# An encoder step with sparse attention and a mixture of experts: the filler products ahead of the experts' loop are taken out

**Profile.** How to read it: one execution, slowest core, us unless ns; L and a number is a source line. 1 busy time by engine, 2 the same in 40 slices (tenths; PEclk the granted TensorE clock), 3 DMA queues, 4 the chain that set the end, 5 groups by cost and what they waited for, 6 DMA issues and landing times.

```text
span 1101.9 us, 13984 instructions
## 1 busy us (share of the span) xinstructions
PE 1048.7 (95%) x5284; PEld 430.7 (39%) x5285; DVE 393.9 (36%) x697; ACT 238.7 (22%) x475; POOL 15.7 (1%) x29
## 2 busy tenths in 40 slices
PE   8989999999999999999999999999999999999996
PEld 7765453333333333333333333333333333333332
DVE  7873357322233222222233333323223223222226
ACT  3334113222221111222122222222112112212112
POOL 1003000000000000000000000000000000000000
PEclk9989899999999999999999999999999999999998
DMA  9750337999999999999999999999999999999992
GB/s 315 290 230 1 147 160 310 428 428 428 428 429 428 428 428 433 437 427 432 435 428 431 435 431 429 435 433 428 433 433 428 433 435 428 432 434 423 427 427 86
DMA packets 28556, 421.82 MB, mean 383 GB/s; under 512 B 5325, under 2 KB 5965, under 8 KB 11546
## 3 DMA queue, kind: packets, MB, share of 16 engines
q1 hardware_dynamic: 28346, 420.93, 90.4%
q10 hardware_dynamic: 192, 0.66, 0.2%
HBM read 420.11 MB, written 1.46 MB: 383 GB/s over the span
## 4 chain that ended last, share of the span: by engine, by line
PE 55%; DMA 34%; DVE 9%; issue 1%; ACT 1%; SPq 0%; DVEq 0%; ACTq 0%
DMA ring<-in_w_dram 34%; PE ps L928 29%; PE ps L954 10%; PE ps L646 4%; PE ps L773 3%; PE ps L991 2%; DVE area L1682 2%; PE ps L907 1%; DVE area L1660 1%; DVE area L1663 1%; DVE area L1656 1%; DVE area L1657 1%; PE ps L625 1%; PE ps L918 1%; DVE late L1442 1%
## 5 line engine op out<-in xcount | busy, mean ns | idle before, releaser
L928 PE MATMUL ps<-ring,area 128*64 128x512 f32 x1536 | 340.9, 594 | 15.9 <-DMA ring<-in_w_dram 15.9
L954 PE MATMUL ps<-ring,area 128*64 128x512 f32 x992 | 224.9, 595 | 0.0
L928 PEld LDWEIGHTS ps<-ring,area 128*64 128x64 f32 x1536 | 107.2, 137 | 225.9 <-issue 190.3
L1682 DVE TENSOR_TENSOR area<-area,ps 128x1024 f32<-128x1024 f32 (+1 forms) x96 | 116.5, 1214 | 55.5 <-PE ps L991 55.5
L1656 DVE TENSOR_SCALAR area<-ps 128x512 f32<-128x512 f32 x31 | 21.4, 692 | 272.2 <-PE ps L928 272.2
L928 PE MATMUL ps<-late,area 128*64 128x512 f32 x512 | 116.1, 595 | 0.0
L954 PEld LDWEIGHTS ps<-ring,area 128*64 128x64 f32 x992 | 67.5, 136 | 120.7 <-issue 118.3
L1289 ACT ACTIVATE area<-area 128x512 f32<-128x512 f32 x31 | 19.5, 629 | 404.4 <-DVE area L1656 404.4
L1648 DVE SCALAR_TENSOR_TENSOR y_sb<-ps,gcol,y_sb 64x512 fp32r<-64x512 f32 x62 | 46.5, 750 | 98.4 <-ACT y_sb L1250 98.0
L991 PE MATMUL ps<-y_sb,giveT 128*128 128x512 f32 x192 | 69.5, 444 | 11.8 <-DVE area L1682 11.8
L898 PE MATMUL ps<-area 128*64 128x512 bf16 x558 | 66.1, 382 | 0.0
(11 more groups left out here) (245 smaller groups left out, 663.5 us busy)
## 6 DMA issues: line engine op xcount, KB each, us to landing
ring<-in_w_dram SPq DMA_DIRECT2D x50, 4096.0 KB, 21.7
ring<-in_w_dram SPq DMA_DIRECT2D x60, 2048.0 KB, 16.4
late<-in_w_dram SPq DMA_DIRECT2D x10, 4096.0 KB, 26.7
late<-in_w_dram SPq DMA_DIRECT2D x12, 2048.0 KB, 15.2
area<-in_w_o_dram SPq DMA_DIRECT2D x1, 4096.0 KB, 14.1
area<-in_w_in_dram SPq DMA_DIRECT2D x1, 2560.0 KB, 16.7
area<-in_w_in_dram SPq DMA_DIRECT2D x1, 2336.0 KB, 9.4
area<-in_w_in_dram SPq DMA_DIRECT2D x1, 2048.0 KB, 20.7
```

Source lines behind the costliest of these rows:

```text
L928: last = mm(ps_gu[g * BLK:(g + 1) * BLK, c, :], x[:, spot(k), :], half_of(w, c, g), start=False, stop=(k == KT - 1))
L954: last = mm(ps_y[g * BLK:(g + 1) * BLK, :], hT[:, c, h, :], w2_t[:, h, c, g * 512:(g + 1) * 512], start=False, stop=(h == 1 and c == 3))
L1682: v.tensor_tensor(acc, acc, src[0:n, :, :], ALU.add).then_inc(done, 1)
```

**Timings so far.**

| | us |
|---|---|
| median of 3 runs | 1105.74 (1102.83 to 1106.24) |
| profiled execution | 1103.82 |
| its span, first to last instruction | 1101.9 |
| PE busy in the span | 1048.7 (95%) |
| DVE, ACT, POOL busy | 393.9, 238.7, 15.7 |
| mean granted clock of PE | 0.991 |
| moved by DMA | 421.82 MB, mean 383 GB/s |

**Task.**

```
h  = LN0(x)
q, k, v, q_idx, k_idx, w_idx, u = h @ w_in
score = sum over 8 heads of w_idx * relu(q_idx . k_idx)        # which keys a query keeps
keep the best 64 keys (72 for the stream), softmax over them, 8 heads of 64
pool  = (trailing means of u over 2, 4, 8, 16 rows - u) @ pool_w * pool_scale
h  = LN1(alpha * h + concat(att, pool) @ w_o)
gates = softmax over the top 4 of 32 of (h @ w_router + b_router)
m  = sum over e of gates[:, e] * (swiglu(h @ w1[e] + b1[e]) @ w2[e] + b2[e])
y  = LN2(alpha * h + m)
```

**Modification.** All `keep_warm` calls ahead of the experts' loop are taken out: before the transposes of tiles 1 and 2, at the start, before the first projection, in `attend`, and at seven places of the routing chain. The helper itself stays, and so do its two calls in the last expert. Nothing else is changed: no wait, no semaphore, no DMA.

```diff
--- before.py
+++ after.py
@@ -607,8 +607,6 @@
             def rows_to_tokT(ready):
 
                 for t, (t0, n, _) in enumerate(tiles):
-                    if t >= 1:
-                        keep_warm(3)
                     pe.wait_ge(normed, t + 1)
                     for j in range(KT):
                         last = tr(ps[:, t * 2 + j // 4 if t < 2 else 4, (j % 4) * P:(j % 4) * P + n] if t < 2 else
@@ -626,7 +624,6 @@
 
 
             pe.wait_ge(ident_ready, 1)
-            keep_warm(12)
             rows_to_tokT(tokT_ps)
 
             def project(i):
@@ -740,7 +736,6 @@
                                       probs[0:n, h * nk + c * P:h * nk + c * P + lw], ident[0:n, 0:n])
                         last.then_inc(probsT_ps, 1)
                         pe_groups[0] += 1
-                keep_warm(3, bank=2)
                 pe.wait_ge(probsT_sb, pe_groups[0])
                 pe.wait_ge(inv_ready, t + 1)
                 tr(ps[0:N_HEADS, 7, 0:n], row_inv[0:n, t, :], ident[0:n, 0:n]).then_inc(invT_ps, 1)
@@ -850,11 +845,8 @@
             mix(2, att_ks, False, True)
             route(0, 2)
             rows_to_ps(1, (4, 5))
-            keep_warm(4)
             route(1, 4).then_inc(router_ps, 1)
-            keep_warm(4)
             rows_to_ps(2, (3,))
-            keep_warm(4)
 
 
             pe.wait_ge(const_ready, 9)
@@ -884,10 +875,8 @@
                 total = mm(ps[:, 5, NE:2 * NE], ones_b[:, :], chosen_b[:, u, :],
                            start=(u == 0), stop=(u == 2))
             total.then_inc(prefix_ps, 1)
-            keep_warm(4)
             pe.wait_ge(pick_ready, 1)
             gather_first(2, True).then_inc(x_first, 1)
-            keep_warm(2)
 
             def gather_rows(one, ready, want, done, e):
 
```

**Effect.** Change in run time: +0.48%.

| | before | changed |
|---|---|---|
| median | 1104.42 us (1102.83 to 1106.24, 6 runs) | 1109.95 us (1107.99 to 1111.22, 6 runs) |
| profiled execution, span | 1103.82, 1101.9 | 1108.64, 1106.8 |
| first refill issued | 175.67 | 180.48 |
| first refill to the end of the span | 926.2 | 926.3 |
| mean granted clock | 0.991 | 0.985 |

The ratio is 1.0048, 95% interval 1.0035 to 1.0061: slower by 5.3 us of 1104.4, and clear of the 0.3% at its lower end. Forecast were 1109.5 us and a slowing of 0.34%. Of the six executions the profiled one is 1.3 us under the median: it and the fastest have a mean granted clock of 0.985, the other four 0.981 or 0.982.

What follows compares the result with a forecast made beforehand. PE up to the first refill at 175.67 us, then a weight-transfer train of fixed length, bound the kernel. 2.3 + 0.8 + 1.4 = +4.5 on 1103.8 gave 1108.3, plus 1.2: 1109.5 us; range 1104 to 1114 for 8 in 10.

Steps and rivals of the forecast that it cites:

- The bound: Expert loop: weight DMA has no hole after the first refill, so a PE delay before it reaches the end.
- Start, +2.3: First projections: PE arrives cold and loses 2.4 us at half clock, less 0.1 for fillers removed.
- Attention, +0.8: Attention tiles: half of one clock fall, +1.3 us, less 0.5 given back by tile 2's filler.
- Routing chain, +1.4: Routing to expert 0: -1.8 us waits returned, +2.4 cold expert 0, +0.8 slower gather_first and turn_x; bounds -1.8 and +3.9.
- (a): Routing chain: PE answers gates_ready at 160.81, no longer behind filler to 161.8; 0.9 us back.
- (b): Routing chain: one-hot moves earlier and the filler holding gather_first goes; 1.3 us back together with gates_ready's gain.
- (d): Routing chain's end: xT is copied by 170.91 but the last filler ends at 171.46; 0.5 us back.
- The 1.2 added for a luckier profile: Whole run: 1.2 us added, some half of the 1.9 by which the profiled run stood under the median 1105.7.
- The first (fillers only in the way): All filler places: clock does not matter, removal gives -2.4 us, so 1101.4 us; chance 0.07.
- The second (cold start only): Only the start runs cold, every later stretch holds the clock: sum 0.0, 1103.8 or 1105.7 us; chance 0.20.
- The third, a fall in every stretch: Clock falls wherever a filler goes: +8.4 us, up to +11, value 1113 us; chance 0.20.
- The fourth (slack in the transfer train): Expert loop: delay stays ahead of it because DMA has slack; 0 to 1 us, 1104.5 us; chance 0.05.

Runs made afterwards that it cites:

- forty fillers: 40 more filler products straight ahead of expert 0, behind all other fillers, added to the kernel before; 1112.77 us, ratio 1.0075.
- the three edits together: Kernel before with shorter routing-chain fillers and tile 2's out, nine more fillers at 62 to 65 us, mix(1, pool) moved inside attend(2); 1098.99 us, ratio 0.9959.

**Why the prediction was right.**

**The bound.** Right, and shown by delays of four kinds: the first refill came 1.8 (start alone), 2.95 (routing chain alone), 9.6 (forty fillers) and 4.8 us later (the changed kernel), and the span grew by 2.9, 3.9, 9.3 and 4.9. The end follows the refill, but only to about 1 us, which is not small beside the terms below.

**Start, +2.3.** Right. +2.57 in the profile. The 0.1 that PE was to get back did not come: the projection started at 16.07 again, 0.09 behind DVE. The cold transposes cost nothing, as said (1.95 and 1.97 us for 1.16, hidden). Alone the term measured 1.7 by the time, and 2.9 in its profile at the end of the first 32 records.

**Attention, +0.8.** In the profile +1.27 - 0.46 = +0.81. That is luck: the sum had half of a fall of 2.6, and what came was a whole one that cost 1.27, since it ended before the dense projections. Alone the fillers of attention are worth 3.4 us, four times the term. The step that failed is "The kernel before keeps the clock through the same stretches with the filler, which is a third of their work at most, so I take half of one fall": the filler was what held it. Without tile 0's three products all three profiled kernels lose it, 8 of 12 executions have the longer times, and a low stretch can last 13.7 us, twice the longest I had rows for.

**Routing chain, +1.4.** +3.97 in the profile and +3.95 in that of the routing chain alone, just over the upper bound of 3.9; by the time 2.3 alone (3.1 by the medians). This term was mis-sized by 2.5 us: the gain by the queue was over-rated and the cold work under-rated. The sign that was named for it, an interval from the first router record of tile 1 to the first up product that is shorter or equal, failed: it is 17.5 us (157.63 to 175.15) for 15.1. The one-hot is answered sooner, but the clock fell at 157.7 already, so the router's products of tile 1, which I had at full speed, took 3.54 for 1.96. Of the 1.3 promised for (a) and (b), 1.0 came (from +1.98 at DVE's logits, 161.28 for 159.30, to +0.98 at gather_first); gather_first gave back 1.74. The 0.5 of (d) did not come either: from turn_x to the first up product it is 2.85 us for 2.32, at the low clock. The first up products took 1.5 more.

**What was not forecast:** -2.5 from the two old low stretches, which the prediction took as given. They shift against the work from one execution to the next: in seven profiled kernels with the same work of PE up to 75 us, the kernel before among them, the first low stretch began anywhere from 64.7 to 67.7, lasted 6.8 or 3.4 us, and was missing once. So the 1.0 us that the first one gave back may be chance; that such shifts are a part of the spread of the kernel before is likely, not shown. The sum of +4.5 on the profiled run against 4.8 measured is thus right by terms that miss in opposite directions: 2.3 + 0.8 + 1.4 as forecast, 2.6 + 0.8 + 4.0 - 2.5 as measured. The 1.2 added for a luckier profile was a guess, and its ground was wrong: with more runs the median of before is 1104.4, 0.6 over its profile and not 1.9. It came out because the changed kernel's profiled execution happened to be 1.3 under its own median. That 1109.5 met 1109.95 to half a us is thus luck; the way and the rough size were forecast from a sound mechanism.

**The rivals.** The first (fillers only in the way) is false by sign. The second (cold start only) is false: three new falls. The rule of the Trainium skill, "TensorE: Matmul & The Clock Gate", section "Why this matters for your kernels", that the clock is kept where PE has no long idle gap between bursts of matmuls, would have made it true. It did not hold here: the fall at 82.6 came with 0.73 us as the longest idle ahead of it, the one at 157.7 with 0.72, the one at 171.4 with 1.70. The third, a fall in every stretch, did not occur in the profile (none at 96 to 100), but the attention-only run shows that it can (at 102.0). The fourth (slack in the transfer train) is false by the 926.3 us from refill to end.

Parts do not add by the ratios: 1.7 + 3.4 + 2.3 is 7.4, together 5.3. Their intervals are 2.6 to 4.5 us wide, so this may be noise in part. For the rest the cause is argued, not shown: a later start shifts PE against the old low stretches, and a fall costs less where DVE sets the pace.

**What to carry to other kernels.**

Where a transfer train bounds the long part, find the one instant that starts it, and cost every edit ahead of it by that instant alone. Before fillers are judged by the waits in which they stand, look at the work behind them: three products of 0.24 us were worth 3 us here, with the logits and eight us of dense work behind them. Dense work of the kernel's own, moved between the small shapes, did more in tile 2 than the filler that stood there and costs nothing; whether a longer filler would have held the clock there too was not tried. And judge a filler by several profiles: where the clock falls differs between executions of the same work.

**What the runs showed of the hardware that was not expected.**

- The granted clock falls without long idle time: with 0.72 us idle in the changed kernel, and in the kernel before with 0.16 ahead of small transposes and 0.27 behind them. What it takes to hold it is not shown.
- Low stretches ahead of the loop lasted between 3.4 and 13.7 us, the longest with PE busy for all of the 12 us from 79 to 91.
- Full clock can do harm: in one execution PE came early to a wait on DVE, idled 1.53 us and lost the clock for longer than it had saved.
- The clock rose where PE had run nothing but transposes: in the kernel without the start's fillers it fell at 15.2 us (0.58 of that us, 0.50 behind it), ahead of the first projection, so it had been up before. The changed kernel, with the same work there, has no such fall.
- The column of the granted clock reads 1.00 ahead of the first recorded change, while in the changed kernel transposes take 1.95 us for 1.16 and L643's records go at half rate; the duration of known instructions is the better clock there.
- Executions of one kernel can fall into groups some 4 to 5 us apart (1098 and 1103 for the three edits together), and the late ones have the lower mean clock (0.991 to 0.993 for 0.997 or 0.998); the one late execution that was profiled has it low from 78.8 to 89.0.
